# Final combine and layer norm merged into the expert stage, choices summed by descending expert; sample values four at a time

## The edit

The stage of its own at the end is gone, and with it one barrier. In the last four steps of the expert stage the queue of SyncE loads choices 7 to 3, once the experts that can hold them are stored, into a ring of six buffers of 512 KB. VectorE adds them. Choices 2, 1 and 0 of three tiles become diagonal products on TensorE, and those of the fourth tile are added on VectorE. The scratch tensor of 4160 rows is filled with zeros during the merge stage. ScalarE computes the variance with a squared pass. In the projection stage the sample values go four samples at a time.

```diff
+CHOICES = [(k, t) for k in range(TOPK - 1, KPE, -1) for t in range(NT)] + [(KPE, t) for t in (3, 0, 1, 2)] + [(k, NT - 1) for k in range(KPE - 1, -1, -1)]
+EARLY = len(CHOICES) - 1
...
-    K0, M0, V0, W0 = 5, 13, 18, 25
+    K0, M0, VALUES, PICKS = 5, 13, (18, 21, 24, 27), (20, 23, 26, 30)
...
                 for p in range(n):
-                    for o in range(2):
-                        j, g4 = (b + o) % 4, b // 4
-                        w = pmt[:, p, 16 * g4:16 * g4 + 32] if mem else ad[:, p, 4 * g4:4 * g4 + 4, :].rearrange("p b h -> p (b h)")
-                        ins = nc.tensor.matmul(g.PS[32 * j:32 * j + 32, 7, :], w, KV[(2 * i + o) % 4][:, p, :],
-                                               start=p == 0, stop=p == n - 1)
-                ins.then_inc(s["v_used"], 2)
+                    w = pmt[:, p, 16 * g4:16 * g4 + 32] if mem else ad[:, p, 4 * g4:4 * g4 + 4, :].rearrange("p b h -> p (b h)")
+                    for j in range(4):
+                        ins = nc.tensor.matmul(g.PS[32 * j:32 * j + 32, 7, :], w, KV[j][:, p, :], start=p == 0, stop=p == n - 1)
+                ins.then_inc(s["v_used"], 4)
...
 phase_merge, SyncE
+            def clear(n):
+                sp.dma_start(g.y_dram[n * 8 * P:(n + 1) * 8 * P, :].rearrange("(p j) d -> p j d", p=P),
+                             zero[:, :].unsqueeze(1).to_broadcast([P, 8, D])).then_inc(s_cleared, 16)
             load_branch_weights(sp, g, x, s_first)
+            sp.wait_ge(s_zero, 1)
+            clear(0)
+            clear(1)
+            sp.dma_start(g.y_dram[4 * 8 * P:T * TOPK, :], zero[0:NB * TOPK, :]).then_inc(s_cleared, 16)
             for i in range(2):
                 sp.wait_ge(s_mm, KC * (i + 1))
                 sp.dma_start(W[i][:, :, :], x["w_o"][...]).then_inc(g.s_bw[i], 16)
+                clear(2 + i)
+            sp.wait_ge(s_cleared, 80)
...
 phase_moe, SyncE
+            landed(NE - 6)
+            landed(NE - 5)
+            for n in range(4 * NT):
+                ring_in(n, s_ring, s["used"])
...
+            landed(NE - 1)
+            ring_in(EARLY, s_ring, s["used"])
+            for t in range(NT - 1):
+                sp.dma_start(late[2][:, t, :], choice(0, t)).then_inc(s_late[0][t], 16)
...
 phase_moe, TensorE, after the last expert
+            for k in (2, 1):
+                for t in range(NT - 1):
+                    late_products(k, t)
...
+            late_products(0, 0).then_inc(s["products"], 1)
...
+            for t in range(1, NT - 1):
+                late_products(0, t).then_inc(s["products"], 1)
...
 phase_moe, VectorE
+            ht_copy(BODY, 0)
+            rows_t(BODY, 2)
+            gated(BODY, 1)
+            ht_copy(BODY, 1)
+            rows_t(BODY, 3)
+            choices(0, 3)
+            gated(BODY, 2)
+            choices(3, 4)
+            ht_copy(BODY, 2)
+            choices(4, 8)
+            gated(BODY, 3)
+            choices(8, 9)
+            ht_copy(BODY, 3)
+            choices(9, EARLY)
...
+            link(choice_add(EARLY, s_ring, s["used"]))
+            neg_mean(3)
+            tile_add(0)
+            tile_norm(0, 3)
+            tile_add(1)
+            tile_norm(1, 0)
+            tile_add(2)
+            tile_norm(2, 1)
+            tile_norm(3, 2)
...
-def phase_final(nc, g, x, y):
...
-        phase_moe(nc, g, x)
-        end_phase()
-        if stop == 10: return
-        wts.close()
-        phase_final(nc, g, x, y)
+        phase_moe(nc, g, x, y)
```

More of the change, by code:

```diff
@@ L57 @@
 NW = 4
+NRING = 6
+KPE = 3
+CHOICES = [(k, t) for k in range(TOPK - 1, KPE, -1) for t in range(NT)] + [(KPE, t) for t in (3, 0, 1, 2)] + [(k, NT - 1) for k in range(KPE - 1, -1, -1)]
+EARLY = len(CHOICES) - 1
 ALPHA = 2.0 ** 0.25
@@ L246, in _ @@
             freed_in = [K0 + m for m in range(8)] + [M0 + m // 2 for m in range(8)] + \
-                       [V0 + m // 2 * 2 for m in range(8)] + [W0 + m // 2 for m in range(8)]
+                       [VALUES[m // 4] for m in range(12)]
             sp.dma_start(tab[:, :], x["page_table"].rearrange("(o b) n -> o (b n)", o=1)).then_inc(s["table_loaded"], 16)
@@ L302, in values @@
             def values(i):
-                mem, b = divmod(2 * i, NB)
+                mem, g4 = divmod(i, 2)
                 n = 2 if mem else PG
                 pe.wait_ge(s["mem_ptc"], 1) if mem else pe.wait_ge(s["sb_a"], 1)
-                if i >= 2:
-                    pe.wait_ge(s["v_masked"], i // 2)
-                for o in range(2):
-                    m = 2 * NB + 2 * i + o
-                    pe.wait_ge(s_kv[m % 4], kv_total(m))
-                for p in range(n):
-                    for o in range(2):
-                        j, g4 = (b + o) % 4, b // 4
-                        w = pmt[:, p, 16 * g4:16 * g4 + 32] if mem else ad[:, p, 4 * g4:4 * g4 + 4, :].rearrange("p b h -> p (b h)")
-                        ins = nc.tensor.matmul(g.PS[32 * j:32 * j + 32, 7, :], w, KV[(2 * i + o) % 4][:, p, :],
-                                               start=p == 0, stop=p == n - 1)
-                ins.then_inc(s["v_used"], 2)
+                if i:
+                    pe.wait_ge(s["v_masked"], i)
+                for j in range(4):
+                    m = 2 * NB + 4 * i + j
+                    pe.wait_ge(s_kv[j], kv_total(m))
+                for p in range(n):
+                    w = pmt[:, p, 16 * g4:16 * g4 + 32] if mem else ad[:, p, 4 * g4:4 * g4 + 4, :].rearrange("p b h -> p (b h)")
+                    for j in range(4):
+                        ins = nc.tensor.matmul(g.PS[32 * j:32 * j + 32, 7, :], w, KV[j][:, p, :], start=p == 0, stop=p == n - 1)
+                ins.then_inc(s["v_used"], 4)
             def pick(i):
@@ L361, in _ @@
                     mem_turn_back()
[L362 to L367, removed]
+                if n in VALUES:
+                    values(VALUES.index(n))
+                if n in PICKS:
+                    pick(PICKS.index(n))
         @block.scalar
@@ L1635, in phase_merge @@
     s_first = [g.sem(f"branch_w0_part{q}_loaded") for q in range(4)]
+    s_zero, s_cleared = g.sem("zero_row_ready"), g.sem("expert_rows_cleared")
     with ExitStack() as ctx:
         tmp = ctx.enter_context(nc.sbuf_tensor("br_tmp", [P, 2, TH], F32))
+        zero = ctx.enter_context(nc.sbuf_tensor("br_zero", [P, D], F32))
         block = ctx.enter_context(nc.Block())
@@ L1667, in _ @@
             link = Link(dve, s_l)
+            nc.vector.memset(zero[:, :], 0.0).then_inc(s_zero, 1)
             for n in range(24):
@@ L2113, in _, with phase_moe @@
             link(V.tensor_copy(g.over[0:1, 0:64], g.PS[0:1, 2, 256:256 + 64]))
-def phase_moe(nc, g, x):
+def phase_moe(nc, g, x, y):
     names = ("o_clear", "o_cleared", "o_quarter", "o_scattered", "o_rows", "xt_copied", "gu_done", "silu_ready", "h_ready", "ht_done", "ht_copied", "y_done",
              "y_copied", "o_gathered", "o_w", "o_xtc", "o_gu", "o_silu", "o_h", "o_ht", "o_htc", "o_y",
-             "o_yc", "o_stored", "icol", "icol_seen", "o_free", "x_zeroed", "residual_rows", "residual_added")
+             "o_yc", "o_stored", "icol", "icol_seen", "o_free", "x_zeroed", "residual_rows", "residual_added", "o_done",
+             "used", "redo_used", "redo_rows", "diagonals", "products", "tile_sum", "tile_var", "tile_out", "norm_loaded", "sample_spread",
+             "sample_turned", "sample_w", "sample_rows", "sample_products", "sample_norm", "sample_out", "sample_link", "act_link", "dve_link", "stored")
     s = {n: g.sem("moe_" + n) for n in names}
+    s_ring, s_redo = ([g.sem(f"moe_{n}{i}_loaded") for i in range(NRING)] for n in ("ring", "redo"))
+    s_late = [[g.sem(f"moe_late{k}_{t}_loaded") for t in range(NT - 1)] for k in range(KPE)]
     s_x, xg, gcol = g.s_x, g.xg, g.gcol
@@ L2139, in phase_moe @@
         hsmp = sb("h_sample", [NB, D])
+        flat = lambda v: v.rearrange("p j k f -> p (j k f)").rearrange("p (s d) -> p s d", d=D)
+        ring = g.OT[:, :, :].rearrange("p c t -> p (c t)")[:, 0:NRING * D].rearrange("p (s d) -> p s d", d=D)
+        acc, late = hrow, [flat(WG[w][:, :, :, :]) for w in (1, 2, 3)]
+        spare = flat(WG[0][:, :, :, :])
+        srow, gain, shift = late[0][0:NB * TOPK, 3, :], late[1][:, 3, :], late[2][:, 3, :]
+        dgv = [xg[w][:, :, :].rearrange("p q c -> p (q c)").rearrange("p (i m) -> p i m", m=P) for w in (1, 2)]
+        dg = lambda k, t: dgv[(3 * k + t) // 6][:, (3 * k + t) % 6, :]
+        sw, swt = sb("sample_w", [NB, NB, TOPK]), sb("sample_wt", [NB * TOPK, NB])
+        tsum, tneg, tvar, trs = (sb(n, [P, NT]) for n in ("tile_sum", "tile_neg_mean", "tile_sq", "tile_rstd"))
+        ssum, sneg, svar, srs = (sb(n, [NB, 1]) for n in ("sample_sum", "sample_neg_mean", "sample_sq", "sample_rstd"))
+        choice = lambda k, t: g.y_dram[t * P * TOPK:(t + 1) * P * TOPK, :].rearrange("(p k) d -> p k d", k=TOPK)[:, k, :]
         block = ctx.enter_context(nc.Block())
@@ L2161, in _, with ring_in, landed @@
```

(165 more changed lines are left out.)

104 lines of the change are left out of this document (removed).

## What the kernel has to compute

```python
def _sb_block(q, q_pos, k, v, k_pos, bias):              # also run for the 8 sample rows on cached pages of k and v
    ...
    return jnp.einsum('bhqk,bkhd->bqhd', a, v.astype(jnp.float32))

def decoder_layer(...):
    ...
    merged = g_sb * (o_sb @ w_br_sb) + g_gdn * (o_gdn @ w_br_gdn) + g_mem * (o_mem @ w_br_mem)
    h = layer_norm(DN_ALPHA * x + merged @ w_o, ln1_g, ln1_b)
    f = moe(h.reshape(B * L, D), ...)                    # sum over 8 choices k of w[t, k] * expert_e(h[t]), plus a shared expert
    y = layer_norm(DN_ALPHA * h + f, ln2_g, ln2_b)
    return y, ...
```

## Where the time went without the edit

| what | us |
|---|---|
| time, median of 3 runs (lowest to highest) | 1782.39 (1781.49 to 1783.05) |
| the profiled execution, own time | 1784.31 |
| its span | 1782.6 |
| TensorE busy in the span | 1671.9 (94%) |
| VectorE busy | 643.2 (36%) |
| ScalarE busy | 309.3 (17%) |
| GpSimd busy | 560.5 (31%) |
| chain that ended last: products of the final stage (L2510) | 2% of the span |

### Profiler output for the unedited kernel

One profiled execution on the slowest core, in us unless ns is written; L12 is line 12 of the kernel. 1 busy time (PEld: TensorE's weight loads), 2 busy tenths in 40 slices (PEclk: granted clock), 3 DMA queues, 4 the chain that ended last, 5 costly groups with the idle time before them and its releaser, 6 DMA issues. The chain is left out here.

```text
span 1782.6 us, 30614 instructions
## 1 busy us (share of the span) xinstructions
PE 1671.9 (94%) x12419; PEld 1319.2 (74%) x12419; DVE 643.2 (36%) x1086; ACT 309.3 (17%) x599; POOL 560.5 (31%) x725
## 2 busy tenths in 40 slices
PE   7999999998869999998999988999999999999937
PEld 6887775556659999887864537888888888888823
DVE  1471003446536665270334663322222222222207
ACT  0000002434531221313000111111111111111111
POOL 3100000320013433000000023666666666666510
PEclk9999998999989999999999989999999999999969
DMA  6576434002010010333141526999999999999547
GB/s 214 186 240 213 142 94 172 12 13 72 24 59 13 13 37 1 72 104 142 66 162 50 226 91 218 372 381 381 390 383 387 388 378 380 375 379 380 226 163 308
DMA packets 110161, 352.38 MB, mean 198 GB/s; under 512 B 19165, under 2 KB 40813, under 8 KB 91004
## 3 DMA queue, kind: packets, MB, share of 16 engines
q1 hardware_dynamic: 87860, 303.48, 46.3%
q0 software_dynamic: 22224, 47.83, 7.8%
HBM read 333.49 MB, written 34.06 MB: 206 GB/s over the span
## 5 line engine op out<-in xcount | busy, mean ns | idle before, releaser
L2268 PE MATMUL PS<-w_gu,moe_xt 128*96 128x128 f32 x2048 | 384.0, 274 | 0.0
L2267 PE MATMUL PS<-moe_xt,w_gu 128*128 128x96 f32 x1920 | 348.3, 263 | 3.5 <-DVE moe_xt L2382 3.5
L2267 PEld LDWEIGHTS PS<-moe_xt,w_gu 128*128 128x128 f32 x1920 | 294.4, 193 | 3.6 <-issue 3.6
L2268 PEld LDWEIGHTS PS<-w_gu,moe_xt 128*96 128x96 f32 x2048 | 254.8, 165 | 0.0
L348 PE MATMUL PS<-XT,in_w 128*128 128x260 f32 x1024 | 230.2, 386 | 5.3 <-PEq L2585 5.3
L2190 POOL DMA_INDIRECT scratch_expert_rows<-moe_y,moe_scol x192 | 192.6, 1003 | 129.6 <-issue 53.9
L348 PEld LDWEIGHTS PS<-XT,in_w 128*128 128x128 f32 x1024 | 194.9, 192 | 39.3 <-issue 9.6
L2183 POOL DMA_INDIRECT rows<-scratch_h,gather_index x180 | 188.0, 1044 | 91.4 <-POOL gather_index L2176 52.7
L2281 PE MATMUL PS<-w_d,moe_ht 128*32 128x256 f32 x3072 | 179.0, 381 | 0.4 <-issue 0.4
L2388 DVE TENSOR_TENSOR moe_h<-moe_sg,PS 96x128 f32<-96x128 f32 x64 | 18.1, 283 | 349.1 <-ACT moe_sgt L2336 349.1
L2281 PEld LDWEIGHTS PS<-w_d,moe_ht 128*32 128x32 f32 x3072 | 93.6, 110 | 61.1 <-issue 0.5
(11 more groups left out here) (445 smaller groups left out, 2066.8 us busy)
## 6 DMA issues: line engine op xcount, KB each, us to landing
w_gu<-in_w_exp_gate SPq DMA_DIRECT2D x64, 1024.0 KB
w_gu<-in_w_exp_up SPq DMA_DIRECT2D x64, 1024.0 KB
w_d<-in_w_exp_down SPq DMA_DIRECT2D x64, 1024.0 KB, 7.2
in_w<-in_w_in SPq DMA_DIRECT2D x16, 1024.0 KB, 6.4
fin_row<-scratch_expert_rows SPq DMA_DIRECT2D x16, 1024.0 KB, 20.6
OT<-in_cache_sb_k SPq DMA_DIRECT2D x24, 256.0 KB, 3.6
OT<-in_cache_sb_v SPq DMA_DIRECT2D x24, 256.0 KB, 3.0
in_q_spread<-scratch_q POOLq DMA_DIRECT2D x16, 256.0 KB, 5.2
```

What stands on the lines that cost most here:

```text
L2267: nc.tensor.matmul(col_major, WG[w][:, j, k, P:2 * P], xt[b][:, k, :], start=first, stop=False)
L2268: nc.tensor.matmul(row_major, xt[b][:, k, :], WG[w][:, j, k, 0:P], start=False, stop=False)
```

## Forecast, written ahead of the run

The prediction took VectorE to pace the end of the kernel after the change. Its sum was 1782.4 - 46 (tail) - 11 (sample values) + 2 (zeros) = 1727 us, range 1716 to 1746.

## Measured

Change in run time: -2.4%.

The changed kernel takes 1739.83 us (median of 4 runs, 1738.89 to 1741.27) against 1782.72 us for the kernel before (4 runs): 42.9 us less, a ratio of 0.9758 with a 95% interval of 0.9741 to 0.9775. The span of its profiled execution is 1737.2 us.

What follows compares the result with a forecast made beforehand.

Steps and rivals of the forecast that it cites:

- The tail: End of the kernel after the experts: with additions in gaps and fewer products, it ends at 1737, 46 us saved.
- the sample values: Projection stage: four products side by side cut TensorE's 22.15 us on sample values to 11.2, 11 us saved.
- the zeros: Merge stage: 17.0 MB of zeros beside 10 MB of weights hide at 390 GB/s; 2 us put down.
- The rival, that the zeros would crawl: Merge stage: zeros at 130 GB/s end the merge 69 us late, time 1794 us; chance of slower 0.03.
- By then choice 0 is there: Tail: choice 0 is loaded when the early additions end at about 1715; last scatter 1707.5, load 5 us.
- VectorE would pace the tail: Final stage: VectorE replaces TensorE as pacer; after 1715 twelve wide passes and small ones remain, some 17 us.
- mostly done before the last expert has landed: Final stage: TensorE's products, cut from six per tile to three, are mostly finished before the last expert's rows arrive.

Runs made afterwards that it cites:

- the three reliefs: Changed kernel with choices loaded over columns 0 to 511 only, 13 late additions over 8 columns, gain loaded early and shift's load left out: 1731.96 us.

## Looking back

### Why the prediction was right in direction and short by 13 us

The forecast was 1727 us, a range of 1716 to 1746; the kernel took 1739.83. The tail gave 15.6 us less than forecast, the sample values 1 us more, and the zeros cost 2 us less. The range was wide enough to hold the miss in its largest term, but the tail did not run as the forecast had it.

**The main cause of the gain** is that the loads of the eight choices overlap the last expert steps, as the forecast had it. With the loads, and VectorE's early additions with them, held back until the last two experts were stored, and all else merged, the kernel took 1764.86 us, 25 us more. The second part is the four-wide sample products: alone they brought 1783.5 down to 1771.45 us. What remains, some 5 us, is a net sum. Without the barrier the first load leaves 10.4 us sooner after the last scatter (2.0 us instead of 12.4), but unless the loads overlap the experts, the merged work from that load to the end takes 67.3 us instead of 62.2.

**Sample values, 11 us forecast: right.** The busy time on them fell from 22.15 to 11.13 us. TensorE had no other slack there: before the change it was busy in all of the 175 us around them, 171 of them with these products and the chunks. The change alone was worth 12 us.

**Zeros hidden under the merge stage, 2 us put down: they cost nothing that shows.** First to last product start spans 86.9 us against 87.0 before, with zeros and weights moving at 401 to 417 GB/s. The changed kernel was 14.9 us ahead at the first of these products and 15.0 us ahead at the last copy of expert rows, so nothing was lost in between. The rival, that the zeros would crawl, did not come about.

**The tail, 46 us forecast: 30.4 us measured** (from the last copy of expert rows to the end, 81.6 us before and 51.2 us after). The step that failed reads: "By then choice 0 is there: the last scatter is issued at 1707.5, and a load of 1 MB took 5 us", and with it that VectorE would pace the tail. Counted from the last copy, the forecast had the last scatter out after 6.5 us and choice 0 loaded after 11.5. In the changed kernel that scatter was out after 10.0 us, its rows were stored and the load issued after 15.0, a wait for which the forecast had no term, and the load was there after 26.3 us, 11.3 us later instead of 5.

The load of 5 us had idle engines. In the changed kernel the load of choice 0 stands at the end of 32 choices of 0.52 MB (16.8 MB), the sample rows (0.26 MB) and the two norm vectors (1.05 MB), 18.1 MB in all, whose first load could go out only at 1662 us. The engines are full with them from 1665 to 1712 us, which makes some 385 GB/s. The additions ahead of choice 0 ended 25 us after the last copy, where the forecast had put their end at 14. The first tile's sum began 30.4 us after the copy, 15 us later than the 15.3 that the forecast implies (one addition of 1.3 us behind those 14). From there to the end the kernel took 20.8 us, where the forecast left 20.7.

The Trainium skill ("DMA: Bandwidth & Descriptors", section Specifications) puts the ceiling of the 16 engines' ports at 435 GB/s. The trace agrees: the tail's stretches at full share move 380 to 412 GB/s, under that ceiling.

**What else stood in those 15 us.** The chain that ended last does not run through the additions: VectorE was done with them and waited 2.7 us for TensorE. It runs through the stores of expert 62, which landed 5.1 us after its last scatter, the load of choice 1 behind them (8.4 us), and TensorE's products (11.8 us). The forecast had these products "mostly done before the last expert has landed", which they were not. Twelve of them took 8.1 us: after a wait of 8.1 us for data TensorE ran at a granted clock of 0.50 (the lower level, 1.2 GHz) until about 1710 us, and only then at 1.00. Twelve such products at 1.00 took 5.41 us in the run with half the choice bytes, narrowed additions and the gain loaded early, so the lower clock cost some 2.7 us here, by estimate.

Halving the choice bytes shortened the tail by 3.9 us only, since it shortens just one link of that chain, the load, by 5.1 us. With half the bytes, narrow additions and the norm vectors out of the way together, the tail fell by 8.9 us to 42.3 us. The first tile's sum then began 21.5 us after the last copy, 6 us later than the forecast implies, and of these 6 us VectorE's wait for TensorE's products is 3.7.

At the end two passes of VectorE took 1.78 and 3.24 us beside GpSimd's passes over the sample rows. Without those passes they took 1.28 us each, and that tail was 2.8 us shorter. These passes lie behind the first tile's sum, where the kernel was not late by the forecast, so this is no part of the 15 us. The kernel without GpSimd's passes and with the three reliefs at once was not tried.

Slow scatters alone are not the cause: with thirteen additions narrowed, expert 62's scatters fell from 2.05 to 0.98 us, yet the last load came no earlier and the kernel took 1744.59 us.

### What to carry to other kernels

When a stage is hidden under another one, add up the bytes that it asks for from the moment when its first load may start, and divide by the rate that the engines reach when full; only then look at the pace of the compute engines. Loads that were fast alone say little of loads that queue behind the stage's own prefetch. And where a chain of store, load and product closes the kernel, price each link as it runs beside full engines: here the rows of an expert were stored after 5.1 us instead of 2.0, and the load behind them took 8.4 us, or 3.2 us with half the bytes.

### What the runs showed of the hardware

An addition on VectorE with two operands in SBUF holds up a scatter of GpSimd, and passes of the two engines hold each other up. In the changed kernel seven additions run back to back from 1682.95 to 1691.40 us, 1.28 us each, one starting every 1.2 us. A scatter that starts among them takes 2.05 to 2.08 us instead of 0.98: it ends 0.85 to 0.87 us after the addition that was in progress when it started. The additions keep their 1.28 us. With the additions narrowed to 8 columns the scatters took 0.98 us. At the end both sides are longer, in the timeline of the changed kernel:

```profile
1724.40 2.34 POOL L2342 TENSOR_TENSOR w_gu<-w_gu 8x1024 f32<-8x1024 f32 x1 [28.44 <-ACT w_gu L2523]
1726.82 3.20 POOL L2344 TENSOR_TENSOR w_gu<-w_gu 8x1024 f32<-8x1024 f32 x1
```

GpSimd's second pass ends at 1730.02, and VectorE's 3.24 us pass at 1731.11, 1.1 us behind it; without GpSimd's passes it took 1.28 us. The Trainium skill ("SBUF — State Buffer", section Who interferes with whom) says that a VectorE instruction with two SBUF inputs contends with a GpSimd instruction that reads SBUF, under a lock that is exclusive. The trace agrees for the passes, with 1.28 against 3.24 us; that a scatter is such an instruction no row here shows.

The rows of an expert were stored 2.0 us after its last scatter had ended when the DMA engines were nearly idle (a share of 0.17, with the loads held back), and 5.1 to 6.0 us after when they were full (0.96 to 1.01, in the changed kernel, with half the choice bytes, and with narrowed additions and the gain loaded early on top of that).

TensorE's granted clock fell to 0.50 while it waited for loads. Twelve product records took 8.10 us in the changed kernel, 5.4 us of that at 0.50; twelve of another choice took 5.41 us at 1.00 in the run with half the choice bytes, narrowed additions and the gain loaded early.
